# A diffusion layer on eight cores: adaLN weights transposed, VectorE sums each product along the row

**Profiler page.** The page is one execution under the profiler, slowest core; times in us unless marked ns, Lnnn a source line. Parts: engine busy times, 40 slices in busy tenths (PEclk is TensorE's granted clock), DMA queues, the critical chain, the costliest instruction groups (busy, mean ns, idle before and its releaser), DMA issues.

```text
span 1183.4 us, 11824 instructions; the slowest of 8 cores (1154.5 to 1183.4 us)
## 1 busy us (share of the span) xinstructions
PE 988.8 (84%) x4576; PEld 565.5 (48%) x4576; DVE 454.5 (38%) x1014; ACT 196.2 (17%) x309; POOL 157.9 (13%) x100
## 2 busy tenths in 40 slices
PE   0689999989798989969899889998997776777676
PEld 0035556357566667757678678654332111111111
DVE  4343332232847586645696974532000000000001
ACT  5122221021222223102113221211100000000000
POOL 0012231022122233302322211000000000000000
PEclk9967878889899999989899889998999999999999
DMA  9989974997777764887856569899999999999996
GB/s 277 298 250 270 284 238 143 294 297 245 244 228 243 233 240 125 265 243 223 300 191 216 181 214 301 278 337 323 332 333 321 331 334 321 334 329 323 331 335 234
DMA packets 97143, 320.64 MB, mean 271 GB/s; under 512 B 11712, under 2 KB 11840, under 8 KB 96448
## 3 DMA queue, kind: packets, MB, share of 16 engines
q1 hardware_dynamic: 97088, 319.90, 84.0%
HBM read 319.33 MB, written 0.52 MB: 270 GB/s over the span
## 4 chain that ended last, share of the span: by engine, by line
DMA 46%; PE 36%; DVE 11%; issue 3%; SPq 2%; ACT 1%; POOL 1%; DVEq 0%
DMA raw<-in_w_stream 20%; DMA ada_w<-in_w_ada 19%; PE bank L1121 10%; DMA raw_work<-in_w_stream 5%; DVE ada_acc L733 4%; PE bank L1274 3%; PE bank L1275 3%; PE bank L1276 3%; DMA raw<-in_w_gates 2%; PE bank L1095 2%; PE bank L1243 2%; PE bank L1096 2%; PE bank L1097 2%; PE bank L1070 2%; SPq L387 1%
## 5 line engine op out<-in xcount | busy, mean ns | idle before, releaser
L426 POOL TENSOR_TENSOR lo<-raw,hi 128x512 fp32r<-128x512 f32 x96 | 157.7, 1664 | 562.4 <-ACT hi L456 562.4
L733 DVE SCALAR_TENSOR_TENSOR ada_acc<-ada_w,cs,ada_acc 128x1024 f32<-128x1024 f32 x120 | 169.9, 1416 | 146.6 <-DMA ada_w<-in_w_ada 143.9
L1274 PE MATMUL bank<-h_hi,hi 128*128 128x512 f32 x448 | 169.5, 378 | 9.9 <-POOL lo L426 9.9
L1121 PE MATMUL bank<-raw,hid 128*64 128x512 f32 x452 | 120.1, 616 | 49.5 <-DMA raw<-in_w_stream 49.4
L1275 PE MATMUL bank<-h_lo,hi 128*128 128x512 f32 x448 | 160.5, 358 | 0.0
L1276 PE MATMUL bank<-h_hi,lo 128*128 128x512 f32 x448 | 159.6, 356 | 0.0
L1121 PE MATMUL bank<-raw,xs 128*64 128x512 f32 x432 | 107.5, 619 | 18.6 <-DMA raw<-in_w_stream 15.6
L1274 PEld LDWEIGHTS bank<-h_hi,hi 128*128 128x128 f32 x448 | 88.7, 198 | 47.9 <-POOL lo L426 20.2
L456 ACT ACTIVATE hi<-raw 128x1024 fp32r<-128x1024 f32 x48 | 50.7, 1057 | 314.8 <-DMA raw<-in_w_gates 190.0
L1070 PE MATMUL bank<-ada_w,cs_wide 128*32 128x512 f32 x256 | 58.2, 766 | 45.7 <-DMA ada_w<-in_w_ada 45.6
L1276 PEld LDWEIGHTS bank<-h_hi,lo 128*128 128x128 f32 x448 | 88.4, 197 | 12.2
(11 more groups left out here) (178 smaller groups left out, 949.2 us busy)
## 6 DMA issues: line engine op xcount, KB each, us to landing
raw<-in_w_stream SPq DMA_DIRECT2D x328, 512.0 KB, 18.6
ada_w<-in_w_ada SPq DMA_DIRECT2D x192, 512.0 KB, 7.3
raw_work<-in_w_stream SPq DMA_DIRECT2D x40, 512.0 KB, 19.2
raw<-in_w_gates SPq DMA_DIRECT2D x32, 512.0 KB, 7.1
x_all<-in_xt SPq DMA_DIRECT2D x4, 1536.0 KB, 17.4
chunk<-in_chunk_t SPq DMA_DIRECT2D x1, 1024.0 KB, 26.4
x_own<-in_chunk_t SPq DMA_DIRECT2D x1, 512.0 KB, 8.1
out<-xs SPq DMA_DIRECT2D x2, 256.0 KB, 2.1
```

The costliest lines, as they stand in the source:

```text
L426: pool.tensor_tensor(lo_of(u)[:, half], raw_of(u)[:, half], hi_of(u)[:, half].bitcast(F32), ALU.subtract).then_inc(lo_done, 1)
L733: dve.scalar_tensor_tensor(acc, w, c, acc, ALU.mult, ALU.add).then_inc(ada_summed, 1)
L1121: mm = pe.matmul(dst[half * OWN:(half + 1) * OWN, :], src[:, 2 * i + half, 0:OWN], raw_of(u)[:, half * HALF:(half + 1) * HALF], start=firs ...
L1274: pe.matmul(dst, wh, h_hi[:, kt, t], start=(kt == 0), stop=False)
```

**Old kernel.**

| what | us |
|---|---|
| three runs | 1160.23, 1165.33, 1167.92 |
| their median | 1165.33 |
| profiled execution, span of the slowest core (3) | 1183.4 |
| profiled execution, span of the fastest core (6) | 1154.5 |
| busy on core 3: TensorE | 988.8 (84%) |
| VectorE | 454.5 (38%) |
| ScalarE | 196.2 (17%) |
| GpSimd | 157.9 (13%) |

**Computes.**

```python
def adaln(cond, w, b):
    return jnp.split(jax.nn.silu(cond) @ w + b, 6, axis=-1)

sh1, sc1, g1, sh2, sc2, g2 = adaln(c, w_ada[layer], b_ada[layer])
csh1, csc1, cg1, csh2, csc2, cg2 = adaln(c_ctx[None, :], w_ada[layer], b_ada[layer])
h_lat = modulate(rms_norm(x, norm1_gain[layer]), sh1, sc1)
h_ctx = modulate(rms_norm(ctx, norm1_gain[layer]), csh1, csc1)
mix_lat, mix_ctx = token_mixer(h_lat, h_ctx, w_in[layer], ...)
x = x + g1[:, None, :] * (mix_lat @ w_out[layer])
h = modulate(rms_norm(x, norm2_gain[layer]), sh2, sc2)
x = x + g2[:, None, :] * squared_relu_mlp(h, w_ff1[layer], w_ff2[layer])
```

**Change tried.** The host transposes the last two thirds of the matrix. Block m = 2 n + half now holds 128 columns of the matrix as partitions (columns 128 n on) and 1024 of the 2048 rows along the partition (the first or the second half); its 512 KB are contiguous. A row of `c` (2048 numbers) is loaded once, broadcast to all 128 partitions, where the accumulator had been (`c_row`, 8 KB per partition), and ScalarE applies silu to it in place. VectorE's operation multiplies a block by 1.0 and by half of that row, writes the products over the block and their sum along the row to one column: `mod2_flat` for the first half, `ada_sums` for the second. After head 7 two additions of 64 columns bring the halves and the bias together. `colsum` and `ada_take` go, and with them their semaphores and VectorE's wait for its own product before. The number of blocks (128), the three places and `ADA_PLAN` stay. The first third is now a tensor of its own, with 16 KB between its rows.

```diff
 def load_unit(u):
                     elif i < 0:
-                        sp.wait_ge(ada_colsum, ADA_GROUPS)
+                        sp.wait_ge(ada_summed, 2 * ADA_COLUMNS)
...
             def load_ada(m):
-                n, k = m // KT, m % KT
                 sp.wait_ge(*((ada_summed, m - ADA_SLOTS + 1) if m >= ADA_SLOTS else (ada1_cols, len(CHUNKS))))
-                src = w_ada[k * P:(k + 1) * P, 2 * D + UNIT * n:2 * D + UNIT * (n + 1)]
-                sp.dma_start(ada_w[:, m % ADA_SLOTS], src).then_inc(ada_landed[m % ADA_SLOTS], 16)
+                sp.dma_start(ada_w[:, m % ADA_SLOTS], w_adat[m]).then_inc(ada_landed[m % ADA_SLOTS], 16)
...
+            sp.wait_ge(ada1_cols, len(CHUNKS))
+            sp.dma_start(c_row[:].rearrange("p a b -> p (a b)"), c_row_in.partition_broadcast(P)).then_inc(c_row_landed, 16)
             for u in (u for u in range(U_V, UNITS) if not 0 <= u - U_OUT < RAW2_WORK):
                 load_unit(u)
...
+            act.wait_ge(c_row_landed, 16)
+            act.activation(c_row[:], c_row[:], ACT.Silu).then_inc(c_row_ready, 1)
             for u in range(U_V, U_F1):
...
-            def ada_take(n):
-                dve.wait_ge(ada_colsum, n + 1)
-                src = B_SUM[:, 0:8]
-                dve.tensor_tensor(mod2_flat[:, 8 * n:8 * n + 8], src, B2[:, 8 * n:8 * n + 8], ALU.add).then_inc(mod2_made, 1)
-
             def ada(key):
 
                 for _ in range(ADA_COUNT[key]):
                     m = ada_next[0]
                     ada_next[0] += 1
-                    n, k = m // KT, m % KT
-                    if k == 12 and n:
-                        ada_take(n - 1)
+                    n, half = m // 2, m % 2
                     dve.wait_ge(ada_landed[m % ADA_SLOTS], 16 * (m // ADA_SLOTS) + 16)
-                    acc, w, c = ada_acc[:, n % 2], ada_w[:, m % ADA_SLOTS], cs[:, k, 0:1]
-                    if k == 0:
-                        dve.tensor_scalar(acc, w, c, None, ALU.mult).then_inc(ada_summed, 1)
-                    else:
-                        dve.wait_ge(ada_summed, m)
-                        dve.scalar_tensor_tensor(acc, w, c, acc, ALU.mult, ALU.add).then_inc(ada_summed, 1)
+                    if m == 0:
+                        dve.wait_ge(c_row_ready, 1)
+                    w, sums = ada_w[:, m % ADA_SLOTS], ada_sums if half else mod2_flat
+                    dve.scalar_tensor_tensor(w, w, 1.0, c_row[:, half], ALU.mult, ALU.mult, accum_out=sums[:, n:n + 1]).then_inc(ada_summed, 1)
...
-            ada_take(ADA_GROUPS - 1)
-            dve.wait_ge(mod2_made, ADA_GROUPS)
+            dve.wait_ge(ada_summed, 2 * ADA_COLUMNS)
+            step(dve.tensor_tensor(mod2_flat, mod2_flat, ada_sums[:], ALU.add))
+            settled()
+            step(dve.tensor_tensor(mod2_flat, mod2_flat, B2, ALU.add))
+            settled()
...
-            def colsum(n):
-                pe.wait_ge(ada_summed, KT * (n + 1))
-                if n:
-                    pe.wait_ge(mod2_made, n)
-                for i in range(8):
-                    mm = pe.matmul(B_SUM[:, i:i + 1], ada_acc[:, n % 2, i * P:(i + 1) * P], ONES[:, 0:1], start=True, stop=True)
-                mm.then_inc(ada_colsum, 1)
...
-            for n in range(ADA_GROUPS):
-                steps.setdefault((ADA_UNIT[KT * n + KT - 1] + 2, 0), []).insert(0, (colsum, (n,)))
...
+    w_adat = w_ada[:, 2 * D:].T.reshape(ADA_COLUMNS, P, 2, UNIT).transpose(0, 2, 1, 3).reshape(2 * ADA_COLUMNS, P, UNIT)
```

More of the change, by code:

```diff
@@ L65 @@
 ADA_GROUPS = 8
+ADA_COLUMNS = 64
 UNITS_AMONG_ADA1 = {15: (0, 1), 31: (2, 3), 47: (4, 5), 63: (6, 7)}
@@ L152, with build @@
 assert len(ADA_UNIT) == ADA_GROUPS * KT, len(ADA_UNIT)
-def build(nc, xt, chunk_t, w_stream, w_gates, w_ada, consts, meet_mask, ws_t, bs_row, out):
+def build(nc, xt, chunk_t, w_stream, w_gates, w_ada, w_adat, c_row_in, consts, meet_mask, ws_t, bs_row, out):
     with ExitStack() as stack:
@@ L173, in build @@
         mod2 = fixed("mod2", [P, 4, KT])
+        ada_sums = fixed("ada_sums", [P, ADA_COLUMNS])
         cs = fixed("cs", [P, KT, 2])
@@ L210, in build @@
         ada_w = work("ada_w", 0, [P, ADA_SLOTS, UNIT])
-        ada_acc = work("ada_acc", 12, [P, 2, UNIT])
+        c_row = work("c_row", 12, [P, 2, UNIT])
         v = work("v", 20, [P, 6, HALF])
@@ L294, in build @@
         vg_made, vg_root, vg_ready, mixed, mix_a_ready = sem("vg_made"), sem("vg_root"), sem("vg_ready"), sem("mixed"), sem("mix_a_ready")
-        ada_summed, ada_colsum, mod2_made, mod2_ready = sem("ada_summed"), sem("ada_colsum"), sem("mod2_made"), sem("mod2_ready")
+        c_row_landed, c_row_ready, ada_summed, mod2_ready = sem("c_row_landed"), sem("c_row_ready"), sem("ada_summed"), sem("mod2_ready")
         sig_made, gate_ready, prep_done = sem("sig_made"), sem("gate_ready"), sem("prep_done")
@@ L1471 @@
             "xt": turned(tokens), "chunk_t": np.concatenate([turned(x[own]), turned(x[partner])], 2), "w_stream": stream,
-            "w_gates": gates[int(flipped)], "w_ada": w_ada, "consts": const, "meet_mask": mask,
+            "w_gates": gates[int(flipped)], "w_ada": w_ada[:, 0:2 * D], "w_adat": w_adat, "c_row": a["c"][0], "consts": const, "meet_mask": mask,
             "ws_t": a["gmlp_w_s"][0][:, chunk_pos[:OWN]][:, :, chunk_pos].transpose(2, 0, 1),
@@ L1480 @@
     out = nc.dram_tensor("out", (P, KT, OWN), F32, kind="ExternalOutput").ap()
-    build(nc, ap["xt"], ap["chunk_t"], ap["w_stream"], ap["w_gates"], ap["w_ada"], ap["consts"], ap["meet_mask"], ap["ws_t"], ap["bs_row"], out)
+    build(nc, ap["xt"], ap["chunk_t"], ap["w_stream"], ap["w_gates"], ap["w_ada"], ap["w_adat"], ap["c_row"], ap["consts"], ap["meet_mask"], ap["ws_t"], ap["bs_row"], out)
     results = run(nc, maps, core_ids=list(range(CORES))).results
```

**Forecast.** A loop of adaLN load, VectorE product and SyncE's wait was taken to pace 240 to 700 us, DMA the rest; -1.0 - 3.4 + 1.4 + 1.7 - 0.9 = -2.2 gave 1163.1 us, range near 1148 to near 1180.

**Outcome.** The edit saved 1.1% of the run time.

| | median us | runs | ratio to before, 95% interval |
|---|---|---|---|
| before | 1166.62 | 4 | |
| after | 1150.14 | 4 | 0.9885 [0.9836, 0.9934] |

The ratio is 13.4 us on 1165 (1165 x 0.0115), and its interval reaches from 8 to 19 us; the two medians alone lie 16.5 us apart. The forecast was 2.2 us less. The time lies where the rival with the quicker contiguous loads stood (1152).

A forecast was written before the change was run, and what follows sets the result against it.

The forecast's parts named there:

- the rival with the quicker contiguous loads: adaLN blocks land quicker once contiguous, -11 us on top of the forecast, giving 1152; chance 0.16.
- Loads: adaLN loads become contiguous: taken as 0, bounds 0 and -11 us (0.5 us on each of 22 chain loads).
- Sums on TensorE: Dropping TensorE's eight groups of sums over partitions: -1.0 us at the sixth, -3.4 at the eighth, 0 at the others.
- The clock penalty of 1.2: At the eighth sum's place, TensorE idles before far_sb, so its slow-clock stretch stays, costing 1.2 of the 4.6 us gained.
- Product: VectorE's new multiply with row sum: 1312 ns, 28 more than now, +1.4 us over 50; bounds -3.1 and +6.4.
- the rival that was made of it: VectorE's multiply with row sum runs at half rate, 2374 ns with the read, giving 1216 us; chance 0.15.
- Products on the chain: VectorE's adaLN products that count for the time: 50 of 128, from 41 by the chain plus nine estimated.
- No wait for the product before: VectorE's consecutive products start 0.09 us sooner per pair; some ten pairs give -0.9 us, bounds 0 and -1.8.
- The eight cheap first products: VectorE's plain scalings of 753 ns become 1312: +0.56 us each, three counted, +1.7 us.
- Row of c: Added 1 MB load and silu activation: cost 0, hidden by 16.10 us of idle time; up to 12.8 uncovered.
- End: Distance from the first work-ring load to the program's end still 485 us; the two final 64-wide additions cost 0.
- the signs named beforehand: Right: listed profile features, also head 7's gate unit about 4 us earlier. Wrong: product over 2 us, landings below 6, new long waits.

The follow-up runs named there:

- after on the old layout: The changed kernel with its transposed blocks laid out in HBM as before, rows of 4 KB lying 48 KB apart, in one tensor with the first third: ratio 0.9978.
- the copy of before: The kernel before, unchanged, run and profiled a second time: ratio 0.9991.
- before with both edits: The kernel before with contiguous blocks for the last two thirds of the matrix and without TensorE's sums over partitions: ratio 0.9907.
- after with its own wait again: The changed kernel with VectorE's wait for its own previous product put back ahead of each of the 127 products behind the first: ratio 0.9874.

**Why the prediction's range held and its size did not, point by point.**

- **The range held by luck.** Its low end, 1148, was added up from TensorE's sums and the product at their best. These did not come at that size; the term that came, the loads, stood in it with 0 and was a rival with a chance of 0.16. By the prediction's own mark of 11.7 us the measured 13.4 counts as faster, to which it gave 0.21, though the interval (8 to 19) holds both sides of the mark.
- **Loads: the step that failed.** The prediction put the contiguous loads at 0, "the smallest landing being one lucky load of each". Alone they gave 9.8 us, and without them the change gave 2.6. The other end of its bound, 0.5 us on each of 22 loads, 11 us, was near, with another make-up. VectorE waits for some fifty of the 128 blocks as they land, more than 22, and each gave less than 0.5: the medians of landing over the eight cores are 6.0 before and 5.7 after, and VectorE waits 16 us less in after than on the old layout, over some 54 waits, 0.3 each. This waiting time is rough, since two executions of the kernel before differ by 9 us in it (137 and 128). The argument against the gain, that long landing times come from several loads in flight, holds for both layouts alike, and the shift showed all the same. The profile of before alone could not give its size. The loads in one piece nearest to the blocks, the gate units, landed later than the blocks' 6.4, so medians spoke against a gain where the two minima spoke for it:

```profile
raw<-in_w_gates SPq DMA_DIRECT2D x32, 512.0 KB, 7.1
```

- **Everything else together** was forecast at -2.2 and measured at -2.6 [-5.4, +0.2] (after on the old layout). The total is near, though the single terms below were not.
- **Sums on TensorE**: forecast -4.4 (-1.0 and -3.4), measured -1.9 [-4.4, +0.7] in before and -2.0 by putting them back. At the eighth the first two shown executions differ by 6.0 us, near the bound of 6.5, and the wait for `far_sb` took its place as said; the copy of before differs from after by only 3.1. Over the eight cores the median of this stretch, from TensorE's being free to `far_sb`, is 8.0 us in the first profile of before, 5.6 to 5.8 in the three others with the sums (the copy of before, before with contiguous blocks, after with the sums) and 3.7 to 4.3 in the six kernels with three places and whole products without them. So 6.0 was one execution's size; the some 2 us of the others fit the measured time. The gap that the prediction started from, 4.6, is 4.7 by its rows (702.94 - 698.22). The clock penalty of 1.2 that was subtracted did not come in after: behind 2.20 us of idle time the clock stayed at 1.00. The shorter idle time is not shown to be the reason, as the copy of before fell to 0.66 behind 1.94 us and the sum, and after with its own wait again (core 5, 672 to 677 us) to 0.66 behind 2.09 us without one.
- **Product**: forecast 1312 ns, 28 more; it became 1225, 59 less, with the read inside. The sign was wrong. On 41 products 59 ns are 2.4 us, which agrees with what is left between before with both edits and after (2.6), but neither is told from 0. The Trainium skill, Vector Engine (DVE) Microarchitecture Reference, section "Points that are easy to get wrong", says that this instruction with two non-bf16 SBUF sources runs at half throughput; at 1225 ns for 1024 elements it does not here, and the rival that was made of it, 2374, is refuted.
- **Products on the chain**: 50 taken, 38 to 43 measured, 28 to 56 with the intervals. The row of the chain alone (52.5 us, 41 products) fits; the nine added from "issue" are neither shown nor excluded.
- **No wait for the product before**: 0.09 a pair forecast, 0.18 seen, some 20 pairs. The Trainium skill, VectorE: DVE Perf Modes, section "The DRAIN you can't avoid", holds that a semaphore after each operation costs nothing extra; the timeline shows 0.18 us for an operation that waits on the one just before, while the time of the program does not show it.
- **The eight cheap first products**, +1.7, were not tried alone.
- **Row of c**: hidden, as forecast; it landed in 6.9 us.
- **End**: "still 485" was wrong by 6 us, half or more of it the shown execution's own.
- Of the signs named beforehand, the product near 1.22, the read of 0.05 to 0.2, no adaLN matmuls on TensorE and over 250 us of SyncE's waits came. Head 7's gate unit starts as soon as TensorE is free, 6.4 us behind it in the first profile of before (698.82 - 692.45) and 3.9 in the copy, which holds the "about 4". A landing below 6 came as well, and it was listed under wrong; three of the eight cores of before lay below 6 already (5.6 to 5.96), so it was a poor sign.

**What to carry to other kernels.**

Where loads are waited for as they land, a few tenths of a us of landing count on each of them, so a change of layout deserves a term of its own: the number of waits times a difference in landing. That difference did not stand in the profile of before; the kernel before with only its layout changed showed it. Arranging such blocks on the host as one piece was worth 10 us here; a transposition alone, with rows 8 KB apart, gave away all of it. And where the queue that issued loads waited 270 us for places, one more place (bought by keeping half of a constant row) gave 25 us, more than the shorter loads and as much as halving every product (20 to 23).

**What the runs showed of the hardware that was not expected.**

Blocks of the same 512 KB, in the same number of DMA packets (97,286 in the whole program in each of the three), landed in 5.6 to 5.9 us in the median as one piece, 5.7 to 6.1 with rows 48 KB apart and 6.2 to 6.3 with rows 8 KB apart. Why the nearer rows are the slower ones is open. The Trainium skill, DMA: Bandwidth & Descriptors, section "Latency and other measured facts", tells of slower copies where rows lie a large power of two apart, and advises to lay tiles out contiguously; the order found here agrees with the advice, and its pitches (512 KB and more) were not run.

A product takes about 1 us more when GpSimd works beside it. VectorE's long products in after, and GpSimd's rows of the same stretch:

```profile
542.43 2.24 DVE L728 SCALAR_TENSOR_TENSOR ada_w<-ada_w,c_row 128x1024 f32<-128x1024 f32 x1 [1.75 <-DMA ada_w<-in_w_adat]
...
553.74 2.20 DVE L728 SCALAR_TENSOR_TENSOR ada_w<-ada_w,c_row 128x1024 f32<-128x1024 f32 x1 [1.29 <-DMA ada_w<-in_w_adat]
```

```profile
542.29 3.53 POOL L428 TENSOR_TENSOR lo<-raw,hi 128x512 fp32r<-128x512 f32 x2 [8.37 <-ACT hi L458]
553.60 3.50 POOL L428 TENSOR_TENSOR lo<-raw,hi 128x512 fp32r<-128x512 f32 x2 [7.78 <-ACT hi L458]
```

Each starts about 0.14 us behind a start of GpSimd's subtraction and takes 2.2 us in place of 1.23; the product at 562.54 above lies beside a third. On all eight cores of after none of the 739 products without GpSimd work beside them took over 1.23 us; the 274 with more than 0.2 us of it took 2.02 us in the median and up to 2.36. The Trainium skill, SBUF — State Buffer, section "Who interferes with whom", says that a VectorE operation with two SBUF inputs contends with a GpSimd operation that reads SBUF; these rows agree, and no run here removed GpSimd's work to show the cause.
